# Delta-rule schedule: up to three steps in a tick, other tick counts in two rounds, decay sums of the first group behind its gates, one matmul for a tile's spread decay

**Profile.** How to read it: one execution, slowest core, us unless ns; L and a number is a source line. 1 busy time by engine, 2 the same in 40 slices (tenths; PEclk the granted TensorE clock), 3 DMA queues, 4 the chain that set the end, 5 groups by cost and what they waited for, 6 DMA issues and landing times.

```text
span 1078.9 us, 21849 instructions; the slowest of 8 cores (1069.5 to 1078.9 us)
## 1 busy us (share of the span) xinstructions
PE 884.5 (82%) x7024; PEld 553.0 (51%) x7024; DVE 568.0 (53%) x1030; ACT 479.6 (44%) x1115; POOL 214.8 (20%) x481
## 2 busy tenths in 40 slices
PE   0274787776778987788778999999999999999996
PEld 0232454443444544345543666666666656666663
DVE  1167688666876687776654333425353435343323
ACT  2257567636666555654565323232333232332311
POOL 5034244222231133323322000001000000000000
PEclk9997899898898999899989999999999999999999
DMA  8999765533001020225910940102020201010000
GB/s 165 190 174 159 108 109 76 76 65 74 20 21 41 2 39 5 37 41 76 164 38 7 183 86 21 60 1 80 1 79 1 80 1 69 11 52 29 9 32 39
DMA packets 42252, 67.90 MB, mean 63 GB/s; under 512 B 4000, under 2 KB 29728, under 8 KB 42144
## 3 DMA queue, kind: packets, MB, share of 16 engines
q0 software_dynamic: 32352, 38.82, 25.3%
q1 hardware_dynamic: 9792, 27.70, 7.9%
HBM read 96.93 MB, written 8.39 MB: 98 GB/s over the span
## 4 chain that ended last, share of the span: by engine, by line
PE 61%; issue 11%; DVE 9%; ACT 9%; DMA 5%; POOL 3%; another core or an unknown queue 1%; DVEq 1%; ACTq 0%; POOLq 0%
PE pb L974 21%; PE pb L993 16%; PE pb L810 11%; PE pb L822 4%; DMA arena<-w_ada 3%; DVE arena L1270 2%; ACT arena L1011 2%; ACT arena L1008 2%; DMA arena<-w_out 1%; PE pb L915 1%; DVE arena L1375 1%; PE pb L859 1%; POOL arena L1442 1%; PE ptb L754 1%
## 5 line engine op out<-in xcount | busy, mean ns | idle before, releaser
L810 PE MATMUL pb<-arena 128*128 128x512 bf16 x896 | 245.3, 407 | 11.6 <-DMA arena<-w_in 9.2
L974 PE MATMUL pb<-arena 128*128 128x256 bf16 x2048 | 228.6, 273 | 1.8 <-DVE arena L1319 1.8
L993 PE MATMUL pb<-arena 128*128 128x512 bf16 x1024 | 228.4, 379 | 0.0
L974 PEld LDWEIGHTS pb<-arena 128*128 128x128 bf16 x2048 | 200.3, 98 | 31.8 <-issue 2.2
L1157 ACT ACTIVATE arena<-pb 128x512 f32<-128x512 f32 x128 | 76.4, 597 | 257.8 <-PE pb L974 240.6
L1399 DVE TENSOR_TENSOR arena<-arena 128x512 bf16<-128x512 f32 x128 | 87.6, 692 | 174.8 <-ACT arena L1157 174.8
L993 PEld LDWEIGHTS pb<-arena 128*128 128x128 bf16 x1024 | 99.6, 98 | 110.9
L1270 DVE SCALAR_TENSOR_TENSOR arena<-arena 128x512 f32<-128x512 f32 x144 | 108.6, 765 | 35.5 <-ACT arena L1055 31.7
L810 PEld LDWEIGHTS pb<-arena 128*128 128x128 bf16 x896 | 81.7, 103 | 85.0 <-issue 32.1
L1440 POOL TENSOR_SCALAR arena<-arena 128x1 f32<-128x1 f32 x64 | 15.0, 234 | 472.1 <-DVE arena L1407 193.2
L822 PE MATMUL pb<-arena 128*128 128x512 bf16 x256 | 69.5, 408 | 6.5 <-DVE arena L1315 5.8
(11 more groups left out here) (171 smaller groups left out, 1198.3 us busy)
## 6 DMA issues: line engine op xcount, KB each, us to landing
arena<-x SPq DMA_DIRECT2D x32, 512.0 KB, 4.8
arena<-w_ff POOLq DMA_DIRECT2D x16, 1024.0 KB, 17.7
arena<-w_ada POOLq DMA_DIRECT2D x12, 1024.0 KB, 17.4
out<-arena SPq DMA_DIRECT2D x16, 512.0 KB, 2.6
arena<-w_in POOLq DMA_DIRECT2D x7, 1024.0 KB, 75.8
arena<-w_out POOLq DMA_DIRECT2D x2, 1024.0 KB, 13.4
arena<-b_ada SPq DMA_DIRECT2D x4, 256.0 KB, 11.6
arena<-w_post SPq DMA_DIRECT2D x2, 256.0 KB, 12.9
```

The source lines that it names most:

```text
L810: i = pe.matmul(ps, lhsT=lhsT, rhs=rhs, start=(kc == 0), stop=(kc == 7))
L974: i = pe.matmul(pbanks[n % 2][:, j * 256:(j + 1) * 256], lhsT=w[:, kc, c0:c0 + 128], rhs=yT[:, kc, g * 256:(g + 1) * 256], start=(kc == 0) ...
L993: i = pe.matmul(pbanks[2 + 2 * t + nh], lhsT=hidT[b % 2][:, f, t * 128:(t + 1) * 128], rhs=ff2_s[:, fc, nh * 512:(nh + 1) * 512], start=(f ...
```

**Old kernel.**

| what | value |
|---|---|
| time, median of 3 | 1081.93 us (1080.32 to 1083.9) |
| profiled execution: its own time / span of its slowest core | 1080.57 us / 1078.9 us |
| spans of the eight cores | 1069.5 to 1078.9 us |
| mean granted TensorE clock by core | 0.948 to 0.967 |
| PE busy | 884.5 us (82%) |
| PEld, DVE, ACT, POOL busy | 553.0, 568.0, 479.6, 214.8 us |
| chain that ended last | PE 61%, issue 11%, DVE 9%, ACT 9%, DMA 5%, POOL 3% |

**Reference program.**

```python
h = rmsnorm(x, pre_mix_norm_w) * (1 + sc_m) + sh_m         # x (2048, 1024) of one core
qkv, z, a, b, s_b, s_c, s_h = split(h @ w_in)
q, k, v = silu(causal_depthwise_conv(qkv))                 # 4 heads x 128; q, k L2-normed
g, beta = -exp(A_log) * softplus(a + dt_bias), sigmoid(b)
# gated delta rule: the kernel takes chunks of one tile, 128 tokens
decay = exp(g_cum[i] - g_cum[j])  for i >= j               # g_cum: running sum of g in the chunk
t_inv = inverse(I + strict_lower(beta * k k^T * decay))
v_new = t_inv (beta v - beta exp(g_cum) k S);  o = exp(g_cum) q S + (q k^T * decay) v_new
S     = exp(g_last) S + (exp(g_last - g_cum) k)^T v_new    # from one chunk to the next
o_dn  = rmsnorm(o) * silu(z);  y_sc = s_b * conv3(s_c * s_h)
x = x + g_m * rmsnorm(concat(o_dn, y_sc) @ w_out)
x = x + g_f * rmsnorm(square(relu(ada_norm(x) @ w_ff1)) @ w_ff2)
```

**Patch.**

`advance()` may release three steps in a tick in every round (two before, except after the last round). The third round has 2 x 6 ticks for output units where it had 2 x 8, the first 28 ticks where it had 30, and the layer norm of the second group begins two ticks later. The `gb` steps are cut anew: steps 0 to 3 (gate functions, running sums of the decay) need only the gates, steps 4 to 6 the squared sums of q and k. In the first group steps 0 to 3 are listed right behind the gates, in the others they are listed a little earlier than before and interleaved. A tile's spread decay is one fp32 matmul of 512 columns (ones as the weights, the triangle times the decay as the moving operand, which POOL now multiplies out) where it was four of 128 columns with the decay as the weights and the triangle moving; adding the mask is one matmul of 512 columns where it was four of 128. SP issues the loads of x for tiles 4 to 7 when the first slice of `w_in` has landed (before: when the last piece of the first `w_ada` weights had).

```diff
...
 START = 0.6
 CHAIN = 0.75
 
-OPS = [0, 2, 8, 0, 0]
+OPS = [0, 2, 6, 0, 0]
 
 
...
                 tk.put(1, 6, ("ssq", g * 4 + c // 2, 0, 0))
                 tk.put(1, tk.room(7), ("ssq", g * 4 + c // 2, 0, 1))
             if c == 7:
-                for k in range(3):
-                    tk.put(1, 10 + k, ("gb", g, 0, k))
-                lag = tk.room(13)
-                for k in range(3):
-                    tk.put(1, lag + k, ("gb", g, 0, 3 + k))
-                group_at[g] = max(group_at[g], tk.now + lag + 2)
+                if g == 0:
+                    for k in range(3):
+                        tk.put(1, 9 + k, ("gb", g, 0, 4 + k))
+                    group_at[g] = max(group_at[g], tk.now + 11)
+                else:
+                    tk.put(1, 9, ("gb", g, 0, 0))
+                    tk.put(1, 10, ("gb", g, 0, 1))
+                    tk.put(1, 10, ("gb", g, 0, 4))
+                    tk.put(1, 11, ("gb", g, 0, 2))
+                    lag = tk.room(12)
+                    for k in (3, 5, 6):
+                        tk.put(1, lag + k // 3 + k // 6, ("gb", g, 0, k))
+                    group_at[g] = max(group_at[g], tk.now + lag + 3)
         elif kind == "z":
             tk.put(1, 0, ("z", idx, 0, 2))
             tk.put(1, 0, ("z", idx, 0, 3))
...
         if more:
             tk.put(0, 0, ("gates", r, 0, 0))
             tk.small.add(tk.now)
+            if r == 0:
+                for k in range(3):
+                    tk.put(1, 1 + k, ("gb", r, 0, k))
+                tk.put(1, tk.room(5), ("gb", r, 0, 3))
             units += spread([("q", r * 12 + c, 0) for c in range(12)], 0, 0.5)
         if 0 < r < NGR:
             part = 0.6 if r == NGR - 1 else 1
...
                 units += spread([("sc", i, p) for i in range(4 * r, 4 * r + 4) for p in range(3)], 0.66, 1)
         units = [it for _, it in sorted(units)]
         if r + 1 < NGR:
-            ln_group(r + 1, 2 if r > 0 else 6, 6 if r > 0 else 3)
+            ln_group(r + 1, 2 if r > 0 else 8, 6 if r > 0 else 3)
         ada = [("ada", j, 0, 0) for j in range(4, 12)] if r == 1 else []
         side = [[("lnb", t, 0, k)] for t in range(TB) for k in range(7)] if not more else []
         if side:
             side.append([("lnb", t, 0, 7) for t in range(TB)] + [("h2", 0, 0, 0)])
-        n_tick = 2 * (len(units) + OPS[r]) if r > 0 else 30
+        n_tick = 2 * (len(units) + OPS[r]) if r > 0 else 28
         t0 = tk.now
         while units or cur or ada or side or (more and tk.now - t0 < n_tick) or (not more and (ready or min(done) < DN_STEPS)):
             n = tk.now - t0
...
             if side and n >= 6 and not (units and side[0][0][1] > 0):
                 for step in side.pop(0):
                     tk.put(1, 0, step)
-            advance(r - START + (n + 1.0) / n_tick if more else 99, 2 if more else 3, tk.now)
+            advance(r - START + (n + 1.0) / n_tick if more else 99, 3, tk.now)
             tk.now += 1
     return tk.listed(), banks.use
 
...
         BST_USE = {j: i for i, j in enumerate([4, 5, 10, 11])}
 
         GBP, GBA = 11, 6
+
+        def lk_at(g):
+
+            return 4 if g == 0 else 3
 
         def ring_done(kind, idx, part):
             return RING_DONE[(kind, idx, part)]
...
                     i.then_inc(ring_pe, 1)
                 elif kind == "gb" and step == 3:
                     pe.wait_ge(gb_pool, GBP * idx + 7)
+                    if idx == 0:
+                        pe.wait_ge(const_in[1], 16)
                     ps = fill(kind, idx, part)
                     g4 = GRP[idx % 2].gl.rearrange("p (t c) -> p t c", t=4)[:, :, 0:4]
                     pe.matmul(ps[:, 0:16], lhsT=tri, rhs=g4)
...
                     if step == 1:
                         pe.wait_ge(*pool_mark(t, "grep"))
                         ps = bank("gr")
-                        for h, hs in enumerate(heads()):
-                            i = pe.matmul(ps[:, hs], lhsT=B.grep[:, hs], rhs=tri, start=(h == 0), stop=True, skip_group_check=True)
-                        i.then_inc(inc, 1)
+                        pe.matmul(ps, lhsT=onesf, rhs=B.grep, start=True, stop=True, skip_group_check=True).then_inc(inc, 1)
                     elif step == 2:
                         pe.wait_ge(qk_dve, 12 * (g + 1))
                         t_free(T1_USE, T1_USE.index(("dn", t)), False)
...
                         if t == 0:
                             pe.wait_ge(const_in[2], 16)
                         ps = set_bank(t, "gr")
-                        for hs in heads():
-                            i = pe.matmul(ps[:, hs], lhsT=ident, rhs=masks[:, 7, :], start=False, stop=True, skip_group_check=True)
-                        i.then_inc(inc, 1)
+                        pe.matmul(v4(ps), lhsT=ident, rhs=bc_mid(masks[:, 7, :]), start=False, stop=True, skip_group_check=True).then_inc(inc, 1)
                     elif step == 4:
                         ps = bank("kk")
                         for h, hs in enumerate(heads()):
...
                         act.activation(out=ax, in_=ax, func=AF.Exp, scale=-1.0).then_inc(gb_act, 1)
                         act.wait_ge(gb_act, GBA * idx + 1)
                         act.activation(out=ax, in_=ax, func=AF.Ln, bias=1.0).then_inc(gb_act, 1)
+                    elif step == 3:
+                        act.wait_ge(ring_pe, ring_done(kind, idx, part))
+                        if idx >= 1:
+                            act.wait_ge(gb_pool, GBP * idx)
+                        act.copy(out=GG, in_=ring_bank(kind, idx, part)[:, 0:32]).then_inc(sm_act, 1)
+                        act.wait_ge(sm_act, SM_AT[("gb", idx)])
+                        old_group(act, idx, "ov")
+                        act.activation(out=G.egl, in_=GG[:, 16:32], func=AF.Exp).then_inc(gb_act, 1)
+                    elif step == 4:
                         act.wait_ge(sm_act, SM_AT[("ssq", 4 * idx + 3)])
                         act.activation(out=Lk.rearrange("p (t h) -> p t h", t=4), in_=ss[:, 16:32].rearrange("p (h t) -> p t h", t=4), func=AF.Ln, bias=EPS).then_inc(gb_act, 1)
-                        act.wait_ge(gb_act, GBA * idx + 3)
-                        old_group(act, idx, "ov")
+                        act.wait_ge(gb_act, GBA * idx + lk_at(idx))
                         act.activation(out=G.vks.rearrange("p (t c) -> p t c", t=4)[:, :, 4:8], in_=Lk.rearrange("p (t h) -> p t h", t=4), func=AF.Exp, scale=0.5).then_inc(gb_act, 1)
-                    elif step == 3:
-                        act.wait_ge(ring_pe, ring_done(kind, idx, part))
-                        act.copy(out=GG, in_=ring_bank(kind, idx, part)[:, 0:32]).then_inc(sm_act, 1)
-                    elif step == 5:
+                    elif step == 6:
                         act.wait_ge(gb_pool, GBP * idx + GBP)
                         act.activation(out=G.vks.rearrange("p (t c) -> p t c", t=4)[:, :, 0:4], in_=Lk.rearrange("p (t h) -> p t h", t=4), func=AF.Exp).then_inc(gb_act, 1)
-                        act.activation(out=G.egl, in_=GG[:, 16:32], func=AF.Exp).then_inc(gb_act, 1)
                 elif kind == "z" and step == 2:
                     act.wait_ge(ring_pe, ring_done(kind, idx, part))
                     pre_free(act, "z", idx)
...
                         pool.tensor_tensor(out=G.gl, in0=gx, in1=ax, op=ALU.add).then_inc(gb_pool, 1)
                         pool.wait_ge(gb_pool, g0 + 6)
                         pool.tensor_tensor(out=s8, in0=s8, in1=coef8.unsqueeze(1).to_broadcast(th), op=ALU.mult).then_inc(gb_pool, 1)
+                    elif step == 5:
                         pool.wait_ge(sm_act, SM_AT[("ssq", 4 * idx + 3)])
                         pool.tensor_scalar(out=G.qeps.rearrange("p (t h) -> p t h", t=4), in0=ss[:, 0:16].rearrange("p (h t) -> p t h", t=4),
                                            scalar1=EPS * DH, scalar2=EPS * EPS * DH, op0=ALU.mult, op1=ALU.add).then_inc(gb_pool, 1)
-                        pool.wait_ge(gb_act, GBA * idx + 4)
+                        pool.wait_ge(gb_act, GBA * idx + lk_at(idx) + 1)
                         pool.wait_ge(gb_pool, g0 + 7)
                         pool.tensor_tensor(out=G.bd.rearrange("p (t h) -> p t h", t=4), in0=s8[:, :, 4:8], in1=Lk.rearrange("p (t h) -> p t h", t=4), op=ALU.subtract).then_inc(gb_pool, 1)
-                    elif step == 4:
                         pool.wait_ge(sm_act, SM_AT[("gb", idx)])
                         pool.wait_ge(gb_pool, g0 + 9)
                         pool.tensor_tensor(out=G.bd, in0=G.bd, in1=GG[:, 0:16], op=ALU.subtract).then_inc(gb_pool, 1)
...
                             pool.wait_ge(*pe_mark(t - NSET, "s3"))
                         else:
                             pool.wait_ge(ln_act, 2 * 8)
-                        pool.tensor_copy(out=v4(B.grep), in_=bc_inner(G.gl[:, t % GT * 8:t % GT * 8 + 4])).then_inc(inc, 1)
+                        if t == 0:
+                            pool.wait_ge(const_in[1], 16)
```

(3 more changed lines are left out.)

**Estimate beforehand.** The prediction took PE's waits in a fixed order, not a full engine, to bound the mixer. From 1082 us it took 7 for the start and 3 for the joined matmuls, the rest net 0: 1072 us, range 1061 to 1083 us.

**After the run.** About level: a run takes 0.20% less time than it did.

The kernel with the change takes 1080.4 us (median of 20 runs), the kernel before beside it 1082.3 us: a ratio of 0.9980, 95% interval 0.9971 to 0.9989. The change is worth 2 to 4 us. Some executions of either kernel fell into a slower state of the chip; the ratios leave them out.

The account below looks back on a forecast made before the run.

Parts of the forecast that it names:

- What bounds the kernel: Mixer, first 600 us: PE's 170 us idle are waits in a fixed order, not a full engine; the MLP is outside.
- The start: Before the second group's gates: 3 us of PE's 9.2 us wait for w_in, 4 us at the decay sums; together 7 us.
- half of the wait for the first group's decay sums: At 98 us PE waits 7.05 us behind POOL; counted 4 us, since the gates wait for their normalised input.
- The joined matmuls: Spread decay and mask of each tile: same columns streamed, 0.1 us saved for each, 3 us over 16 tiles.
- POOL's longer multiply: POOL's multiply for the spread decay is a step ahead of its user and costs nothing.
- Three steps in a tick and the shorter rounds: Mixer rounds: delta rule catches up after its late start, shorter rounds move work to the tail; net 0.
- The strongest way to the other side: Three dependent steps close together: 11 PE waits of 2 us become 20, 18 us against 10 won, 1090 us; slower 0.15.

**Why the prediction was right in direction and wrong in size.**

A gain of 10 us was forecast, and 2 to 4 us came.

The main cause: the change wins 5.7 us before the second group's gates and loses 3.3 us in the second round (from the second group's gates to the third's; the figures of this paragraph are means over the eight cores), a loss for which the sum has no term. In that round the same matmuls keep PE busy 4.0 us longer at a lower granted clock, 0.907 against 0.943 before. It is not the lead that is used up: with the whole change but the new start the second round is just as long (138.7 us against 139.0 with the change and 135.7 before). The third and fourth round together are as long as before (342.6 us against 342.3), so some 2 us are left; in a second profile of the same kernel 6.3 us are won, 2.9 us lost and 0.7 us won behind that. The third and fourth round lose nothing because the third round has four ticks fewer: with the new start and the new order of the gate steps alone they take 345.6 us, with these ticks taken out as well 341.6 us. That puts six more delta-rule steps ahead of the fourth group's gates (224 instead of 218), and the third round takes them in without growing: PE idles 3.0 us less.

- **What bounds the kernel.** The forecast said that PE's waits in a fixed order bound the mixer and that the MLP would not move. The MLP's stretch did not (454.8 us busy of 479, 454.3 us before). In the mixer it is the waits, but also the clock at which PE works between them.
- **The start, forecast at 7 us.** The forecast counted 3 us of PE's wait for the first slice of w_in and half of the wait for the first group's decay sums. At the second group's gates the cores stood 5.0 us earlier on the mean (101.5 us against 106.5 us), and 6.8 us in a second profile. The size was right there, and so was the reason for half: the wait for the sums, 7.05 us, went, and the gates behind it now wait 4.59 us for their normalised input, from DVE. The wait for w_in shrank by 3.6 us. Adding it to the end unchanged held too, as far as the runs show: with the whole change but the start the kernel took 1.0057 of the time before, with the start 0.9963, which is 10 us (some 2 us of them because that kernel's first round is 2.2 us longer than before).
- **The later groups' gate steps, not in the forecast.** The step that failed is that the sum ends with the start and the joined matmuls and puts the rest of the change at nothing; of the earlier and newly cut gate steps of the later groups it says no word. With the new start and these steps alone the kernel took 1.0013 of the time before: together they win nothing. All eight kernels that have the new cut have a second round of 137.9 to 139.6 us, with the start and without, with two steps in a tick and with three; it was 135.7 us before and 137.2 us with three steps alone. With two steps a part of the loss is seen as a wait: listed earlier, the gate functions make ACT load two tables of 1.28 us ahead of a copy that PE needs, where it loaded one, and PE waits 5.76 us instead of 4.13 us. With three steps this wait is no longer than before (3.9 us in the kernel after), and the loss is busy time at the lower clock. In the third round the wait is there with three steps as well: ACT reaches the gate functions before a copy that PE needs, waits 2.12 us for POOL and loads two tables of 1.28 us, and PE stands for 5.00 us. With these steps one tick later the third round shrinks from 132.8 to 128.4 us in the profile; in the time it is not resolved (0.9956 of the time before, interval 0.9942 to 0.9971, against 0.9963 for the whole change), and the second round stays at 139.6 us.
- **The joined matmuls, forecast at 3 us.** Nothing: with four matmuls put back the ratio to the kernel before was 0.9958, against 0.9963 for the whole change on like chips. The mis-sized term is the 0.1 us a matmul group that were to be saved between the pieces; two tiles took 1.90 us joined and 1.95 us in pieces, which is 0.02 us a tile, and a tile's mask took 0.38 us joined and 0.39 us in pieces. POOL's longer multiply, forecast to cost nothing (1.04 us against 0.62 us), did cost PE some waits, 2.5 us in all against 1.3 us.
- **Three steps in a tick and the shorter rounds, forecast at net 0.** The forecast was that three steps let the delta rule catch up and that the shorter rounds move work to the tail. Neither is so in the lists. Three steps alone leave the delta rule at 116 steps instead of 115 at the third group's gates and at 218, as before, at the fourth's; the kernel took 1.0006 of the time, so the 0 came out, but by luck: PE idled 2.7 us less in the second round and was busy 4.2 us longer. The shorter third round moves six steps out of the tail, and put on top of the new start and gate steps alone it takes the ratio from 1.0013 to 0.9967, 5 us that the sum has at 0.
- **The strongest way to the other side, more waits of PE.** The forecast was that three dependent steps listed close together make PE wait more often. PE's idle time did not grow: 30.7 us in the second round, 31.4 before, and 28.7 with three steps alone. The cost came as busy time: the same round had PE busy 108.4 us with three steps alone, 104.2 before. The forecast looked for it in the waits and had no term for the clock.

How far this is shown: in the second round PE is busy longer on all eight cores and the clock lower on seven. That the order of three steps lowers the clock without an earlier start or new gate steps is shown by the kernel before with three steps in a tick and nothing else: clock 0.894 there, and 0.950 against 0.956 over its timed executions. But the clock alone does not set the length: with two steps a tick put back in the whole change it is 0.922, PE idles 2.2 us more, and the round stays at 138.6 us. The size is less sure: the profiled execution of the kernel before has a mean clock of 0.960, above the 0.956 of its timed ones, so a part of the 4.0 us can belong to that execution. In the third round the 2.4 us of longer busy time are not the clock alone: the six steps moved there add 2.7 us where nothing but the ticks was changed. That the later groups' gate steps are behind the longer rounds is read from the waits and from what the kernels have in common; no kernel has the new start with the old cut of these steps, so their price in time stays open, and so does that of the third round's ticks without the start. One fall of the clock was followed: PE had stood still (a wait of 2.01 us for DVE), and then four projection matmuls took 1.90 us instead of 1.03 us; a wait of 1.90 us in the kernel before had no fall behind it. No run held the clock up by force.

**What to carry to other kernels.**

Give every part of a change a term in the sum, those meant to cost nothing too: a step listed one tick earlier can put a table load ahead of a copy that another engine waits for. Cut the trace at points with the same work behind them, count the work from the lists, and compare length, busy time and granted clock of each stretch, to see which part paid and which cost. Where PE's pauses lie counts beside how long they are, since the work behind a pause can run at half the clock. Undoing a part and doing it alone can give different answers (the start: 0.9% one way, nothing the other way); look then for what else the two kernels do not share. A small count that sets how many steps a stretch takes in can be worth as much as a rewritten start.

**What the runs showed of the hardware that was not expected.**

- A longer matmul is no cheaper where the pieces already overlap: an fp32 piece of 128 columns has 275 ns in the record, one of 512 columns 592 ns, but two tiles take 1.95 us and 1.90 us.
- The same joined matmul took 592 ns as the median and 1201 ns at the longest, twice as much, where the granted clock was 0.50. The Trainium skill (TensorE: Matmul & The Clock Gate, section Part 1: The HAM clock gate) gives the clock two levels, 1.2 and 2.4 GHz, and the rows agree.
- Fewer waits need not mean a faster round: with three steps alone PE idled 2.7 us less in the second round and was busy 4.2 us more.
